# The attention stage of a two-layer diffusion block: row tiles for the scores, values stationary for the product, and a three-step pipeline

**Profile.** How to read it: one execution, slowest core, us unless ns; L and a number is a source line. 1 busy time by engine, 2 the same in 40 slices (tenths; PEclk the granted TensorE clock), 3 DMA queues, 4 the chain that set the end, 5 groups by cost and what they waited for, 6 DMA issues and landing times. The chain is left out here.

```text
span 3594.8 us, 43419 instructions
## 1 busy us (share of the span) xinstructions
PE 3053.6 (85%) x12015; PEld 1346.5 (37%) x12016; DVE 1330.0 (37%) x1595; ACT 725.4 (20%) x1110; POOL 1224.0 (34%) x1210
## 2 busy tenths in 40 slices
PE   4898969887998997899569989997996999989981
PEld 0444534432232332233135457774542332223320
DVE  0312122514443443344256333432333444444443
ACT  0210001111222222223111022331111222222220
POOL 0000010066565664566300000000045655555653
PEclk7899989898999999899779986767998999999995
DMA  7331075238979878997471000003226999999986
GB/s 314 137 146 50 5 273 219 104 125 327 321 244 345 277 245 312 318 348 233 131 283 57 0 1 1 0 0 149 111 104 249 305 342 333 376 363 335 356 269 216
DMA packets 150710, 748.17 MB, mean 208 GB/s; under 512 B 29530, under 2 KB 30682, under 8 KB 96116
## 3 DMA queue, kind: packets, MB, share of 16 engines
q1 hardware_dynamic: 95300, 571.99, 40.1%
q0 software_dynamic: 55344, 175.33, 19.0%
HBM read 623.08 MB, written 124.14 MB: 208 GB/s over the span
## 5 line engine op out<-in xcount | busy, mean ns | idle before, releaser
L1820 PE MATMUL ps<-arena,bc 128*64 x2224 | 1014.7, 610 | 64.6 <-DVE ht L1921 48.1
L1821 PE MATMUL ps<-ht,bc 128*64 128x512 f32 x2224 | 1014.7, 610 | 0.0
L1775 POOL DMA_INDIRECT bc<-h,kv x580 | 580.0, 1000 | 248.1 <-issue 132.5
L1820 PE MATMUL ps<-arena,st 128*64 x1112 | 522.5, 614 | 61.4 <-ACT st L1870 59.9
L1787 POOL DMA_INDIRECT y<-st,kv x139 | 410.6, 2954 | 464.7 <-DVE st L1909 306.1
L1820 PEld LDWEIGHTS ps<-arena,bc 128*64 128x64 f32 x2224 | 300.4, 140 | 663.5 <-issue 648.6
L1821 PE MATMUL ps<-ht,st 128*64 128x512 f32 x1112 | 522.8, 614 | 0.0
L1921 DVE COPY ht<-arena 128x4096 f32 x141 | 326.1, 2313 | 129.9 <-DMA arena<-exp_w_down 129.6
L1909 DVE TENSOR_SCALAR st<-ps,slots 128x512 f32<-128x512 f32 x139 | 104.3, 751 | 725.3 <-DMA y<-st,kv 638.0
L1820 PEld LDWEIGHTS ps<-arena,st 128*64 128x64 f32 x1112 | 151.3, 141 | 409.6 <-issue 409.5
L1821 PEld LDWEIGHTS ps<-ht,bc 128*64 128x64 f32 x2224 | 300.4, 140 | 0.0
(11 more groups left out here) (258 smaller groups left out, 2966.0 us busy)
## 6 DMA issues: line engine op xcount, KB each, us to landing
arena<-exp_w_gate SPq DMA_DIRECT2D x128, 1024.0 KB, 7.2
arena<-exp_w_up SPq DMA_DIRECT2D x128, 1024.0 KB, 9.4
arena<-exp_w_down SPq DMA_DIRECT2D x128, 1024.0 KB, 11.7
arena<-ada_w SPq DMA_DIRECT2D x8, 3072.0 KB, 18.5
arena<-ada_w POOLq DMA_DIRECT2D x24, 1024.0 KB, 8.6
arena<-y SPq DMA_DIRECT2D x36, 512.0 KB, 7.8
xres<-st SPq DMA_DIRECT2D x28, 512.0 KB, 5.2
y<-gt SPq DMA_DIRECT2D x24, 512.0 KB, 5.8
```

Of the source, the lines that this page charges most:

```text
L1775: g.indirect_dma_start(out=self.rows(parity)[:, c * 256:(c + 1) * 256], out_offset=None, in_=h2, in_offset=bass.IndirectOffsetOnAxis(ap=m. ...
L1820: te.matmul(out[0:UNIT], lhs[:, 0:UNIT], first, start=start, stop=stop)
L1821: return te.matmul(out[UNIT:P], lhs[:, UNIT:P], second, start=start, stop=stop)
```

**Starting point.**

| | us |
|---|---|
| median of 3 runs (3579.17 to 3601.25) | 3584.49 |
| the profiled execution, its own time | 3596.57 |
| its span, first to last instruction | 3594.8 |
| of that, the attention stage (2102.15 to 2446.31) | 344.16 |

**Computes.**

```python
s_band = jnp.einsum("bnqhgd,bnkhd->bnhgqk", qb, kb).astype(jnp.float32) * scale
s_band = jnp.where(valid[None, :, None, None], s_band, -jnp.inf)
s_ctx = jnp.einsum("bnqhgd,bkhd->bnhgqk", qb, kc).astype(jnp.float32) * scale
p_band, p_ctx = sink_softmax([s_band, s_ctx], snk)
o = (jnp.einsum("bnhgqk,bnkhd->bnqhgd", p_band.astype(v.dtype), vb)
     + jnp.einsum("bnhgqk,bkhd->bnqhgd", p_ctx.astype(v.dtype), vc))
```

**Change tried.** The attention stage is written anew.

- **Scores.** The transposed queries and keys of key/value head 0 lie on partitions 0 to 63 and those of head 1 on 64 to 127, so a step's two heads use different halves of the array's rows and different PSUM banks (0 and 1 for the band, 2 and 3 for the context). The columns are as many as before. One transpose makes both heads' queries (4 to a tile, 8 before) or keys (10 in all, 20 before).
- **Padding.** There are no padded keys, values or masks: the first and last tile have 4 key tiles (512 columns), the others 5 (640). The loop is unrolled in the program's code.
- **Value product.** It is made once for each query tile, not in each step: values are stationary (64 columns, one head in each half of the array's columns) and the probabilities of four steps are moving (512 columns). It gives the output already turned, so its transposes fall away.
- **Denominator.** POOL writes each step's reciprocals onto a diagonal (`diag`), PE multiplies the diagonals by a matrix of ones (`spread`, 2 products of 512 columns to a tile), ACT copies the result (`r_out`) and DVE multiplies the product by it (`o_out`).
- **Pipeline.** In iteration s, PE makes the scores of step s and turns round step s-2; three score buffers hold s, s-1 and s-2. ACT scales the context scores of s, then does the exponentials of s-1, then copies two groups of four transposes of s-2. DVE does the band and maximum of s, the reciprocal of s-1 and the third group (two transposes) of s-2. The transposes use banks 4 and 5 by turns, so PE's third group waits for ACT's copy of the first. In iterations with j = 2 the value product and `spread` of the tile before follow; in those with j = 1 the next tile's queries are turned.
- **Around it.** The rotation in `OddProjections` writes the queries in pairs (4 DVE instructions of half the size for 2), and `od_w_out` of the second layer is loaded by 3 transfers in place of 1, with its rows in the new order. The semaphores of five stages share the name prefix `mix`.

```diff
 class MixOut: load_weights
+            for h in range(KVH):
+                sp.dma_start(dst[h * DH:(h + 1) * DH, 0:4, :],
+                             wout[h * QW // 2:(h + 1) * QW // 2, :].rearrange("(k p) n -> p k n", p=DH)).then_inc(self.wl, 16)
+            sp.dma_start(dst[:, 4:KT, :], wout[QW:, :].rearrange("(k p) n -> p k n", p=P)).then_inc(self.wl, 16)
 class Attention: pool
+            g.tensor_tensor(self.diag(t)[:, :, j, :], along(m.ident[:, :], 1, [P, 2, P]), along(self.small(i, 4), 2, [P, 2, P]),
+                            ALU.mult).then_inc(self.diag_made, 1)
 pe
+        def score(i):
+            t, j = divmod(i, 4)
+            n, first = self.band_width(t), self.key_tiles(t)[0]
+            lhs = [self.qt(t)[h * DH:(h + 1) * DH, j, :] for h in range(KVH)]
+            for h in range(KVH):
+                te.matmul(m.bank(h, n), lhs[h], self.kt(h, first, n), start=True, stop=True)
+            for h in range(KVH):
+                last = te.matmul(m.bank(2 + h, CTX), lhs[h], self.kt(h, LT, CTX), start=True, stop=True)
+            last.then_inc(self.scored, 1)
+        def turn_p(i):
+            pe.wait_ge(self.exped, i + 1)
+            for g, part, _ in self.groups[i]:
+                if n >= 2:
+                    pe.wait_ge(*self.user_of(n - 2))
+                for a, (h, c) in enumerate(part):
+                    last = te.transpose(m.bank(4 + n % 2)[:, a * P:(a + 1) * P],
+                                        self.scores_of(i)[:, h, c * P:(c + 1) * P], m.ident[:, :])
+                last.then_inc(self.turned, 1)
+        def p_v(t):
+            keys = self.key_tiles(t)
+            for c, u in enumerate(keys):
+                for h in range(KVH):
+                    last = te.matmul(m.bank(6)[h * DH:(h + 1) * DH, :], m.kv[:, u * 2 * KVW + KVW + h * DH:u * 2 * KVW + KVW + (h + 1) * DH],
+                                     self.pt(t)[:, h, c].rearrange("p j n -> p (j n)"), start=(c == 0), stop=(c == len(keys) - 1))
+        def spread(t):
+            for h in range(KVH):
+                last = te.matmul(m.bank(7)[h * DH:(h + 1) * DH, :], self.ones64(),
+                                 self.diag(t)[:, h].rearrange("p j n -> p (j n)"), start=True, stop=True)
+        for s in range(self.UNITS + 2):
+            if s < self.UNITS:
+                if s:
+                    pe.wait_ge(self.band_out, s)
+                    pe.wait_ge(self.ctx_out, s)
+                score(s)
+                if j == 1 and t < LT - 1:
+                    turn_q(t + 1)
+            if s >= 2:
+                turn_p(s - 2)
+                if j == 2 and t >= 1:
+                    p_v(t - 1)
+                    spread(t - 1)
 act
+            if s < self.UNITS:
+                act.wait_ge(self.scored, s + 1)
+                a.mul(self.scores_of(s)[:, :, n:n + CTX],
+                      m.ps[:, 2 * BANK:4 * BANK].rearrange("p (h c) -> p h c", h=2)[:, :, 0:CTX], DH ** -0.5).then_inc(self.ctx_out, 1)
+            if 1 <= s <= self.UNITS:
+                act.wait_ge(self.maxed, i + 1)
+                for h in range(2):
+                    a.activation(x, x, ACT.Exp, bias=self.small(i, 1)[:, h:h + 1], accum_out=self.small(i, 3)[:, h:h + 1])
+                a.activation(self.small(i, 2), self.small(i, 2), ACT.Exp).then_inc(self.exped, 1)
+            if s < self.UNITS and j == 1 and t < LT - 1:
+                q_out(t + 1)
+            if s >= 2:
+                for g in range(2):
+                    act.wait_ge(self.turned, (self.upto[i - 1] if i else 0) + g + 1)
+                    self.take_group(a.copy, i, g).then_inc(self.pt_a, 1)
+                if j == 3 and t >= 1:
+                    r_out(t - 1)
```

More of the change, by code:

```diff
@@ new lines, in __init__ @@
+        self.q_sb, self.scored, self.band_out, self.ctx_out, self.maxed = self.signals("mix", "q_sb scored band_out ctx_out maxed")
+        self.exped, self.den, self.diag_made, self.turned, self.pt_a = self.signals("mix", "exped den diag_made turned pt_a")
+        self.pt_d, self.product, self.r_made, self.r_sb, self.o_out = self.signals("mix", "pt_d product r_made r_sb o_out")
+        self.ones_made = self.own("mix_ones")
+        self.groups, self.upto = [], []
+        for i in range(self.UNITS):
+            parts = [[(h, c) for c in range(4)] for h in range(KVH)]
+            if len(self.key_tiles(i // 4)) == 5:
+                parts.append([(h, 4) for h in range(KVH)])
+            self.groups.append([(g, part, self.copied(i, g)) for g, part in enumerate(parts)])
+            self.upto.append((self.upto[-1] if i else 0) + len(parts))
@@ L1192, in p_v @@
-    def p_v(self, pe, t, j):
-        m, te = self.m, self.nc.tensor
-        i = 4 * t + j
-        pe.wait_ge(self.pt_sb, i + 1)
-        pe.wait_ge(self.o_sb, i)
-        for h in range(2):
-            for c in range(5):
-                tile = t + c if c < 3 else LT + 2 + c - 3
-                last = te.matmul(m.bank(7)[:, h * DH:(h + 1) * DH],
-                                 self.pt(j % 2)[:, (5 * h + c) * P:(5 * h + c + 1) * P],
-                                 m.ht[:, ds(self.V_AT + tile * KVW + h * DH, DH)], start=(c == 0), stop=(c == 4))
-        last.then_inc(self.product, 1)
@@ new lines, in p_v @@
+        def p_v(t):
+            for sem in (self.pt_a, self.pt_d):
+                done = [count for i in range(4 * t + 4) for _, _, (s, count) in self.groups[i] if s is sem]
+                if done:
+                    pe.wait_ge(sem, max(done))
+            if t:
+                pe.wait_ge(self.o_out, t)
+            keys = self.key_tiles(t)
[3 more added lines that the diff above has]
+                                     self.pt(t)[:, h, c].rearrange("p j n -> p (j n)"), start=(c == 0), stop=(c == len(keys) - 1))
+            last.then_inc(self.product, 1)
@@ new lines, in pe, with user_of, buffer_free, take_group @@
+        p_v(LT - 1)
+        pe.wait_ge(self.r_sb, LT - 1)
+        spread(LT - 1)
+    def user_of(self, n):
+        i = next(i for i in range(self.UNITS) if self.upto[i] > n)
+        return self.groups[i][n - (self.upto[i - 1] if i else 0)][2]
+    def buffer_free(self, eng, i):
+        if i >= 3:
+            eng.wait_ge(self.turned, self.upto[i - 3])
+    def take_group(self, copy, i, g):
+        t, j = divmod(i, 4)
+        part = self.groups[i][g][1]
+        n = (self.upto[i - 1] if i else 0) + g
+        bank = self.m.bank(4 + n % 2, len(part) * P).rearrange("p (c n) -> p c n", n=P)
+        dst = self.pt(t)[:, :, 4, j, :] if g == 2 else self.pt(t)[:, g, 0:4, j, :]
+        return copy(dst, bank)
@@ L1287, in o_out, with q_out @@
[L1287 to L1294 removed]
+        def q_out(t):
+            act.wait_ge(self.q_t, t + 1)
+            a.copy(self.qt(t), m.bank(7).rearrange("p (j n) -> p j n", j=self.QPK)).then_inc(self.q_sb, 1)
```

357 lines of the change are left out of this document (147 added, 210 removed).

**Effect.** The edit saved 3.4% of the run time.

The kernel after takes 3463.72 us in the median of 4 runs (3455.35 to 3465.08), against 3581.83 us for the kernel before in the same session (3576.9 to 3601.25). The ratio is 0.9661, with a 95% interval of 0.9625 to 0.9696: 118 us less, 3.4%. The prediction was 3485 us, within 3443 to 3545.

The account below looks back on a forecast made before the run. PE was taken to set the pace, through columns more than waits. 24 iterations of 5.9 us, 10 of 3.9, seven value products of 6.7 and smaller terms made the stage 243 us for 344: 3485 us, range 3443 to 3545.

Parts of the forecast that it names:

- The loop and its terms: Attention stage, inner iteration: scores, ACT's scaling, exponentials and first copy, then PE's third group; 4.85 us at full clock, 6.3 at half.
- From scores to reader: Inner iteration, start of the scores to their reader, with half of the columns saved by overlap: 1.4 us at full clock.
- the step from PE's third group to the next scores: Inner iteration, after ACT's copy: two transposes and changeover, 0.4 us at full clock, 0.65 at half.
- scaling and exponentials: Inner iteration, ACT: scaling of 512 context columns 0.6 us, then the exponentials of the step before 1.85 us.
- The signs named beforehand: Profile after: scores to DVE 2.5 us or less, third group waiting, value products 5 to 10 us, no wait for POOL.
- the first six iterations: Start of the attention stage: iterations with only two groups of transposes, 3.6 us at full clock and 3.9 otherwise.
- ACT runs dry in the value product: Once a tile: value product and `spread` add in full, 5.3 us at full clock, 10.5 at half, while ACT lacks work.
- I expect most iterations at half: Attention stage's clock: three inner iterations in four at half clock, one at full, so 5.9 us each.
- The sum for full clock throughout: Rival, attention stage: overlap and full clock nearly throughout, stage 203 us, gain 140, kernel 3444 us; chance 0.12.
- all iterations at half: Rival, attention stage: overlap but half clock throughout, stage 282 us, gain 61, kernel 3524 us; chance 0.19.
- The estimate from its Part 3: Scores: two row tiles would gain 1.54, not full overlap, making the stage some 10 us longer than the sum.
- The weight load: Start of `MixOut`: three transfers move the same bytes with two more issues on SP, costing 1 us, between 0 and 2.

Follow-up runs that it names:

- The run with 128 columns: Kernel before, with 128 moving columns for 64 in each step's value product, half of the result unused: 3514.1 us, ratio to before 0.978.
- the shared product: Kernel after, with each tile's value product shared out over four iterations, between the second and third group of transposes: 3421.9 us, ratio to before 0.953.

**Why the prediction was right, point by point.**

**The loop and its terms: right.** The forecast for an inner iteration at full clock was 4.85 us, and it is 4.59. From scores to reader 1.4 was said and 1.39 measured; the step from PE's third group to the next scores 0.4 and 0.37; the two terms between, scaling and exponentials, 2.45 and 2.21, since ACT's instructions start before the one ahead has ended, which I had counted only for the exponentials. Value product and `spread` 5.3 and 5.31. The start of the stage 3.2 and 3.0. The row tiles overlap in full. The signs named beforehand came true: 1.4 us from the scores to DVE, the third group waiting for ACT, value products of 5.3 to 7.0 us with ACT idle in them, no wait for POOL. One term was too high: the first six iterations, forecast at 3.6 to 3.9, took 1.9 to 3.4, 2.8 on average.

**ACT runs dry in the value product: right**, and shown by the run that hides it: 39 us less, some 35 of them at one clock.

**The clock: the term that was mis-sized.** "I expect most iterations at half" was the step that failed. I judged by PE's busy share, 2.2 us of columns in 4.85, and took 0.75 of the iterations at half clock; the stage stood at 0.93. The sum for full clock throughout, which I had made a rival with a chance of 0.12, was 203 us, and the stage took 193. The run with 128 columns shows where the reading of the trace went wrong: before, the clock was low with products of 64 columns for 128 columns of weights, and with 128 columns in their place it stood at 0.96. The scores of before stood on 64 of 128 rows besides; that this matters is shown for the kernel after (0.70 and 0.90), not for before. The rows of before had both facts, and I used them only as durations. The step at half clock in the earlier trace rows was misread too: its 10.8 us have a clock of 0.66 on average, and a step wholly at half clock, as from 2204.89 to 2217.62 in the trace of before, takes 12.7. No term of the sum rests on the 10.8; those of scores and transposes were read where the clock was at half. What the forecast then had as one gain of 101 us are two: work and waits, and the clock. In the old pipeline the clock alone is worth 87 us by the 128-column run; how the 151 us part in the new one depends on the order in which one takes the steps.

**The rule on transposes.** In the profile after, iterations with ten transposes stand at full clock. The Trainium skill, TensorE: Matmul & The Clock Gate, Part 4, says that transposes do not count as busy. The case that the prediction made of it, all iterations at half, did not come: with ten transposes in most of them the mean is 0.93, and 1.00 with the shared product. Whether transposes count for the clock by themselves no run parts, since scores and products stand beside them in every iteration. The estimate from its Part 3, two row tiles at the efficiency of four and 10 us more, is not seen: of the 1.07 us that full overlap had to save in an iteration, 1.06 are saved.

**Around the stage.** The rotation was covered: `OddProjections`' matmuls have 1.4 us of idle time again. The weight load was mis-sized, 5 us for 1 (0 to 2).

**Sizes, and luck.** A gain of 118 us was measured between medians for 99 predicted, which looks closer than the working was. The stage gave 151 in the profiled pair for 101; 5 went to the load, and some 5 to later starts and other stages, which moved by as much between executions of one code (the stage's start lies between 2100.5 and 2111.6 us in the twelve runs). The other 23 are that the profiled execution of before was 15 us above its kernel's median and that of after 8 below its own; the stage's clock, and with it its time, varies between executions, in the three profiles of after's stage by some 10 us. So the gain of the stage was half as much again as forecast, and that the total came within 21 us of the forecast is in part luck.

**What to carry to other kernels.**

Where PE is busy and its clock still low, try passes that use more of the array, rows or columns, before counting passes; wider operands that nobody reads can pay, as they did here for 2.2%. Then look at what each engine does while another has its long piece of work: the same instructions, placed where PE waited anyway, gave half as much again as this rewrite. And measure the transfers that a new layout needs, since their bytes alone did not give their price: one arrangement of the same 4 MB cost 5 us more here and the other 41.

**What the runs showed of the hardware.**

- The granted clock of PE differed with the use of the array: with as many passes of as many columns it was 0.70 with scores on 64 rows and 0.90 on 128, and with equal loads of weights 0.67 at 64 columns and 0.96 at 128. With the same passes it also differed with PE's waits: 0.81, 0.93 and 1.00.
- Two float32 products on different halves of the rows or columns passed together where they stood next to each other in PE's order (four passes of 384 columns in 0.74 us, and in 1.39 on the same rows); with ten passes of one half before ten of the other they did so only in part (7.9 us for 5.3).
- Two transfers of 1 MB onto 64 partitions each ran at about half the rate of one onto 128 (213 GB/s for 413, with the DMA engines busy in both). Four of 512 KB with a source in two pieces took some 5 us of SP's queue each and moved 51 GB/s at a DMA share of 0.13.
